# Triangular inverse by block doubling: both matmul rounds of a level on the odd column blocks only

**Profiler page.** One profiled execution on the slowest core, in us unless ns is written; L12 is line 12 of the kernel. 1 busy time (PEld: TensorE's weight loads), 2 busy tenths in 40 slices (PEclk: granted clock), 3 DMA queues, 4 the chain that ended last, 5 costly groups with the idle time before them and its releaser, 6 DMA issues.

```text
span 1515.5 us, 20621 instructions
## 1 busy us (share of the span) xinstructions
PE 1319.4 (87%) x7574; PEld 1141.4 (75%) x7574; DVE 933.1 (62%) x1178; ACT 722.9 (48%) x927; POOL 157.5 (10%) x145
## 2 busy tenths in 40 slices
PE   4989997999899989869995289999999999999960
PEld 4989897988798879647774268887888888888840
DVE  5753455345533553333224678888888888888837
ACT  5441224133413341242223067777777777777723
POOL 0010111011101110111110011111111111111000
PEclk9999999999999999759996589999999999999985
DMA  7100010001010100234331279999999999999848
GB/s 195 43 15 29 15 43 16 29 20 37 16 29 27 30 15 1 112 111 117 100 95 40 97 277 364 363 379 379 381 391 382 377 384 367 383 375 373 336 174 332
DMA packets 37024, 274.49 MB, mean 181 GB/s; under 512 B 8040, under 2 KB 8168, under 8 KB 23656
## 3 DMA queue, kind: packets, MB, share of 16 engines
q1 hardware_dynamic: 27032, 250.88, 45.1%
q0 software_dynamic: 9216, 17.06, 2.9%
q10 hardware_dynamic: 720, 5.73, 1.1%
HBM read 260.67 MB, written 29.49 MB: 191 GB/s over the span
## 4 chain that ended last, share of the span: by engine, by line
PE 61%; DVE 15%; ACT 11%; issue 10%; DMA 2%; ACTq 0%; DVEq 0%; POOLq 0%; POOL 0%
PE bank L1124 6%; PE bank L1126 6%; PE bank L1125 6%; PE bank L510 6%; PE bank L512 6%; PE bank L511 6%; DVE w_lo L743 5%; ACT w_hi L622 4%; PE bank L1245 3%; PE bank L1243 3%; PE bank L434 3%; PE bank L435 2%; PE bank L436 2%; ACT xgT_hi L640 2%; DVE arena L896 1%
## 5 line engine op out<-in xcount | busy, mean ns | idle before, releaser
L743 DVE TENSOR_TENSOR w_lo<-w_raw,w_hi 128x2048 fp32r<-128x2048 f32 x192 | 433.4, 2286 | 68.4 <-ACT w_hi L622 68.4
L622 ACT ACTIVATE w_hi<-w_raw 128x2048 fp32r<-128x2048 f32 x192 | 357.2, 1916 | 19.7 <-PE bank L512 13.5
L1124 PE MATMUL bank<-xn_hi,p_hi 128*128 128x346 f32 (+1 forms) x672 | 232.0, 345 | 3.5 <-DVE p_lo L1525 3.5
L1126 PE MATMUL bank<-xn_hi,p_lo 128*128 128x346 f32 (+1 forms) x672 | 219.1, 326 | 0.0
L1125 PE MATMUL bank<-xn_lo,p_hi 128*128 128x346 f32 (+1 forms) x672 | 219.0, 326 | 0.0
L510 PE MATMUL bank<-w_hi,xgT_hi 128*128 128x512 f32 x512 | 206.6, 403 | 2.9 <-DVE xgT_lo L889 2.9
L512 PE MATMUL bank<-w_hi,xgT_lo 128*128 128x512 f32 x512 | 200.9, 392 | 0.0
L511 PE MATMUL bank<-w_lo,xgT_hi 128*128 128x512 f32 x512 | 200.6, 392 | 0.0
L1124 PEld LDWEIGHTS bank<-xn_hi,p_hi 128*128 128x128 f32 x672 | 129.9, 193 | 5.2 <-DVE p_lo L1525 3.2
L1125 PEld LDWEIGHTS bank<-xn_lo,p_hi 128*128 128x128 f32 x672 | 129.7, 193 | 0.7 <-issue 0.7
L1126 PEld LDWEIGHTS bank<-xn_hi,p_lo 128*128 128x128 f32 x672 | 129.2, 192 | 0.0
(11 more groups left out here) (237 smaller groups left out, 2057.9 us busy)
## 6 DMA issues: line engine op xcount, KB each, us to landing
w_raw<-in_w_down SPq DMA_DIRECT2D x32, 2048.0 KB, 9.8
w_raw<-in_w_gate SPq DMA_DIRECT2D x31, 2048.0 KB, 10.5
w_raw<-in_w_up SPq DMA_DIRECT2D x31, 2048.0 KB
p_raw<-in_w_tiles SPq DMA_DIRECT2D x28, 512.0 KB, 3.5
arena<-in_tokens SPq DMA_DIRECT2D x20, 416.0 KB
arena<-y_rows SPq DMA_DIRECT2D x8, 1024.0 KB, 12.1
h_rows<-arena SPq DMA_DIRECT2D x10, 416.0 KB
xn_rows<-arena SPq DMA_DIRECT2D x10, 416.0 KB
```

The lines of the kernel that those rows point to most:

```text
L622: nc.scalar.activation(w_hi[m][:, half], wraw[m][:, half], ACT.Copy).then_inc(hi_done[m], 1)
L743: nc.vector.tensor_tensor(w_lo[m][:, half], wraw[m][:, half], w_hi[m][:, half].bitcast(F32), ALU.subtract).then_inc(lo_done[m], 1)
L1124: nc.tensor.matmul(out[:, 0:n], p_hi[slot][:, k, :], hi, start=(k == 0), stop=False)
L1126: m = nc.tensor.matmul(out[:, 0:n], p_lo[slot][:, k, :], hi, start=False, stop=(k == KD - 1))
```

**Timings so far.**

- median of 3 runs: 1517.64 us (1516.69 to 1518.26)
- the profiled execution: 1517.29 us, its span 1515.5 us
- PE / PEld / DVE / ACT / POOL busy: 87% / 75% / 62% / 48% / 10% of the span
- chain of waits, by engine: PE 61%, DVE 15%, ACT 11%, issue 10%, DMA 2%
- `z` matmuls (L1245), `rz` matmuls (L1243): 480 records each, 50.9 and 47.9 us busy
- masks of `z` on VectorE (L1645): 72 operations, 35.1 us busy

**Task.**

```python
def gated_delta_rule(q, k, v, g, beta):
    ...
    decay = jnp.exp(jnp.where(incl, g[..., :, None] - g[..., None, :], -jnp.inf))
    kb = k * beta[..., None]
    lower = jnp.where(strict, jnp.einsum('bhnid,bhnjd->bhnij', kb, k) * decay, 0.0)
    eye = jnp.eye(GDN_CHUNK, dtype=q.dtype)
    rhs = jnp.concatenate([v * beta[..., None], kb * jnp.exp(g)[..., None]], axis=-1)
    sol = lax.linalg.triangular_solve(lower + eye, rhs, left_side=True, lower=True,
                                      unit_diagonal=True)
    u, w = sol[..., :DV], sol[..., DV:]
    ...
    def step(S, inp):
        v_new = u_c - jnp.einsum('bhik,bhkv->bhiv', w_c, S)
        ...
```

**Change tried.** Level n changes only columns of `rT` in odd blocks (the second s columns of each 2s). Both matmul rounds now run over those columns alone: `z` reads them from `rT` with strides and writes them side by side in PSUM, `zz` holds them packed, `rz` multiplies the packed `zz`, and VectorE subtracts the packed product from the odd columns of `rT`. A matmul's moving side has 52, 52, 48, 48, 72 and 40 columns in the levels 1 to 6 in place of 104. The masks are packed in the same way when the constants are made. The number of matmuls, their weights (104x104) and the order of the work stay as they are.

```diff
+def odd_width(n):
+
+    return {1: 52, 2: 52, 3: 48, 4: 48, 5: 72, 6: 40}[n]
+
+
+def odd_columns(n):
+
+    s = 1 << n
+    if n >= 5:
+        return np.arange(s, C)
+    return np.concatenate([np.arange(b + s, b + 2 * s) for b in range(0, C - C % (2 * s), 2 * s)])
...
-        lev.append(pairs.T if n else pairs)
+        if n:
+            m = np.zeros((C, C))
+            cols = odd_columns(n)
+            m[:, :len(cols)] = pairs.T[:, cols]
+            pairs = m
+        lev.append(pairs)
...
+        def odd(a, n):
+
+            s = 1 << n
+            if n >= 5:
+                return a[..., s:C]
+            b = C // (2 * s)
+            names = "p a" if len(a.shape) == 3 else "p"
+            return a[..., 0:b * 2 * s].rearrange(f"{names} (b t s) -> {names} b t s", t=2, s=s)[..., 1, :]
...
                         elif name.startswith("rz"):
-                            m = nc.tensor.matmul(o, tI[0:C, c, :], zz[0:C, c, :], start=True, stop=True)
+                            w = odd_width(int(name[2:]))
+                            m = nc.tensor.matmul(bmat(g, w)[0:C, n, :], tI[0:C, c, :], zz[0:C, c, 0:w], start=True, stop=True)
                         else:
-                            m = nc.tensor.matmul(o, lM[0:C, c, :], rT[0:C, c, :], start=True, stop=True)
+                            level = int(name[1:])
+                            m = nc.tensor.matmul(bmat(g, odd_width(level))[0:C, n, :], lM[0:C, c, :],
+                                                 odd(rT[0:C, c, :], level), start=True, stop=True)
...
                     elif name.startswith("rz"):
-                        m = nc.vector.tensor_tensor(rT[0:C, s], rT[0:C, s], bmat(g)[0:C], ALU.subtract)
+                        level = int(name[2:])
+                        new, ps = odd(rT[0:C, s, :], level), bmat(g, odd_width(level))[0:C]
+                        if level < 5:
+                            ps = ps.rearrange("p a (b s) -> p a b s", s=1 << level)
+                        m = nc.vector.tensor_tensor(new, new, ps, ALU.subtract)
                     else:
-                        m = nc.vector.tensor_tensor(zz[0:C, s], bmat(g)[0:C],
-                                                    lev[:, int(name[1:]), :].unsqueeze(1).to_broadcast([C, n, C]), ALU.mult)
+                        level = int(name[1:])
+                        w = odd_width(level)
+                        m = nc.vector.tensor_tensor(zz[0:C, s, 0:w], bmat(g, w)[0:C],
+                                                    lev[:, level, 0:w].unsqueeze(1).to_broadcast([C, n, w]), ALU.mult)
```

**Predicted.** The prediction took TensorE, paced by its weight loads, to bound the kernel where the change acts. With 0 us from its matmul rounds and 1.7 us saved by VectorE over four heads, it forecast 1516 us, range 1511 to 1519 us.

**Effect.** New time over old: 1.0076, so slower.

| | before | after |
|---|---|---|
| median | 1517.64 us (1516.69 to 1519.38, 5 runs) | 1530.18 us (1526.15 to 1530.94, 5 runs) |
| ratio | | 1.0076, 95% interval 1.0061 to 1.0091 |
| span of the profiled execution | 1515.5 us | 1528.3 us |
| mean granted TensorE clock | 0.937 | 0.927 |

The account below looks back on a forecast made before the run.

Parts of the forecast that it names:

- Fewer moving columns don't make TensorE faster: In the two matmul rounds, weight loads set the pace at 91 ns each, so 960 narrower records gain 0 us.
- VectorE's shorter operations: Shorter VectorE work before level 5's last transposes and before the scan saves about 0.15 and 0.28 us a head.
- The sum: Over four heads: 0 us from TensorE's two matmul rounds and 1.7 us saved by VectorE, giving 1516 us.
- the way to slower: TensorE's clock falls before level 6; its 40 records at half pace cost 14 us over four heads, about 1530 us; slower 0.12.

**Why the prediction was wrong.**

The main cause: the matmuls of the sixth and last level, cut from 104 to 40 moving columns, no longer keep TensorE's clock up. They stand right behind a wait of 2.3 us for ScalarE (1.3 us in the last head). The clock falls from 2.4 to 1.2 GHz (granted 1.00 to 0.50) in that level or just ahead of it and stays down over the start of the scan, the serial part that follows; the kernel went from 1517.64 to 1530.18 us (ratio 1.0076, 1.0061 to 1.0091). With only level 6 narrowed it took 1531.59 us (1.0084), and with TensorE's matmuls put back to 104 columns and VectorE's operations left narrow 1517.77 us (1.000, 0.999 to 1.0009).

The columns decide above all how long the clock stays down. At this place in the heads 1 to 3 of the profiled executions:

| level 6 | kernels | heads with a fall | each lasts |
|---|---|---|---|
| 104 columns | before, TensorE at full width, levels 1 to 4 narrow, level 5 narrow | 6 of 12 | 3 to 4 us |
| 40 columns | after, levels 5 and 6 narrow, level 6 narrow | 9 of 9 | 7 to 14 us |
| 40 columns, filler matmuls in the wait | after with fillers | 0 of 3 | |

Some of these falls begin in the wait or in the two matmuls behind it, before level 6. So the clock can fall there at either width; what 40 columns changed is that it fell in every head and stayed down longer.

The prediction said 1516 us, 1511 to 1519, point by point:

- **Fewer moving columns don't make TensorE faster: right at a given clock.** Twenty weight loads of 104 columns take 1.91 us whether the matmuls beside them move 104, 72 or 8 columns, and in one run with the clock held, 40 columns. So halving the columns of 960 matmul records gained nothing. The Trainium skill, page "TensorE: Matmul & The Clock Gate", section "LDWEIGHTS (loading the stationary operand)", has a weight load cost its columns over 1.2 GHz, an estimate of 87 ns for 104; the trace has 91 ns from one load to the next at a granted clock of 1.00, so it agrees there. At 0.50 the same 20 loads took 3.59 us, 173 ns from one to the next, which is twice that.
- **VectorE's shorter operations give about 0.4 us a head: right where they could be seen.** Predicted were 313 and 226 ns for groups of 160 and 80 elements; measured 322 and 240 ns. In the run with full-width matmuls head 1 gained 0.27 us before the scan and 0.12 us between the levels 5 and 6 (0.28 and 0.15 us predicted). Its whole time did not show the gain: the ratio was 1.000 (0.999 to 1.0009), and 1.7 us less would be 0.9989, just outside.
- **The step that failed: the clock was carried over unchanged.** The sum priced the two matmul rounds at 0 us because their pace stays, and took the level of 1.00 in level 6 from the kernel before. The fall was named as the way to slower, with 1530 us, but with a chance of only 0.12, as if narrower matmuls were a side issue. What argued against that was in the trace of the kernel before: TensorE idle just ahead of level 6 (2.3 us, 1.3 us in the last head), the clock down to 0.54 soon after that level in the last head, and in head 3 down already inside level 6, from 468.3 to 471.7 us. The prediction read the clock of the last head only. The range of 1511 to 1519 us left out the case that came.
- **The size of that rival was right, its sum was not.** It charged 3.6 us a head for the 40 records of level 6 at half pace. In head 1 that level costs 1.4 us more, since the clock falls in it and not before it, and the scan behind it 2.4 us more, which the sum had left out. The heads cost 3.7, 2.3, 3.0 and 2.5 us, so that its 1530 us for 1530.18 us measured is in part luck. In the heads 3 and 4, 1.2 and 1.4 us of this lie ahead of level 6, at dips behind the narrow first level.

The time follows the clock. Taking the two levels as 1 and 0.5, a mean clock of 0.937 over 1515.5 us is 191 us at the lower level, and 0.927 over 1528.3 us is 223 us. The 32 us more cost 12.8 us, about 0.4 us for each (the mean clocks are rounded, so the 32 us hold to about 3 us). Among 25 executions of the kernel before, those with a mean clock of 0.938 took 1516.0 to 1516.6 us and the one with 0.931 took 1527.88 us, although their code is the same.

The rival causes fell. VectorE's strided and packed operations stayed in the run at 1517.77 us; that they do harm only together with narrow matmuls was not tested by a run with narrow matmuls alone. The levels 1 to 4, whose rounds have projections behind them, gave 0.9999 (0.9981 to 1.0016) when packed alone, and level 5 alone, with 72 columns, gave 1.0006 (0.9996 to 1.0015). Level 1 is an exception on a small scale: its first round, 52 columns behind a wait of 1.0 us, was followed by a dip of 3 to 7 us in 4 of 12 heads of the profiled executions that narrow it, and in none of 20 that leave it at 104 columns. Why only the heads 3 and 4 had one stays open. The wait is the other half of the cause: with eight filler matmuls of 512 columns in it and all rounds left narrow, the median was 1521.18 us (1.0023), and in the profiled execution of 1513.07 us the clock stayed at 1.00 through level 6 of heads 1 to 3. That the fillers help only in part in other executions, up to 1527.46 us, was seen only by their time and mean clock; at which place the clock falls in those stays open. It also stays open how narrow level 6 may be: only 104 and 40 columns were tried there.

On what sets the clock, the Trainium skill, page "TensorE: Matmul & The Clock Gate", Part 1, has a monitor that sets it by how busy TensorE has been recently. The traces agree that idling and a lower clock go together, but the busy share of the records doesn't tell the two kernels apart: from 169 to 171 us of the profiled executions both kernels show TensorE busy for 2.00 of 2.00 us and the same number of weight loads within one, at a clock of 1.00 with 104 moving columns and 0.91, on its way to 0.51, with 40.

**What to carry to other kernels.**

Before you cut the moving columns of matmuls that are paced by their weight loads, know that the cut gains nothing on TensorE and takes work away that may hold its clock; look at the granted clock around the place, and at waits of TensorE next to it. Cut where long dense matmuls stand on both sides (levels 2 to 4 here: no dip of the clock behind them). Leave full width where the engine has just idled, or put work in the wait, though here that gave back only 9 of 12.5 us. A round that costs nothing at either width is best judged by the clock of what comes behind it.

**What the runs showed that was not expected.**

- One level of forty short matmul records, 3.8 us of a head, decided the clock for the start of the following scan: narrowing them alone moved the time by 0.84%.
- The changed kernel with the fillers did more work and ran in 1513.07 us once, below the fastest of all executions of the kernel before (1515.9 us), and in 1527.46 us another time. Two executions of one program can differ by 14 us, and the only difference on record between them is the mean clock (0.938 and 0.928).
- Short runs cost VectorE little: a subtraction of 208 elements in runs of 2 and 4 (the levels 1 and 2) took 372 ns, and one of 208 without 365 ns.
